# The end of a gated linear recurrence: order of the last weight unit, the output gating and the norm's root

## The diff under test

The last unit of the input projection (unit 31, the gate of head 7) goes behind the head sums and the sums of squares on TensorE. VectorE gates unit 30 behind the last level's copies. The squares go by bank; VectorE multiplies the outputs of each head by the norm's weights and the gate ahead of the root (for head 7 by the weights alone), and the sums of squares and the root then stand in the outputs' own PSUM banks. Behind the root there is one product for each head. The projection's input is kept in `fxH` and `fxL` in place of `aH` and `aL`, which unit 31 still reads, and the input of the FFN behind it in `aH` and `aL`. ScalarE's conversion of unit 35, which needs unit 31's slot, comes at the end of its part. The diff, without the lists of semaphores and a changed signature:

```diff
@@ -74,7 +74,7 @@
 H_F, H_Q, H_Z0, H_IV, H_Z1 = 0, 8, 16, 17, 25
 H_OWNER = "v" * 32
 H_PAIRS = (17, 19, 21, 23)
-LEVEL_AT = {18: 0, 20: 1, 22: 2, 24: 3, 26: 4, 27: 5, 29: 6, 30: 7, 31: 8}
+LEVEL_AT = {18: 0, 20: 1, 22: 2, 24: 3, 26: 4, 27: 5, 29: 6, 30: 7}
 POWERS_AT = {16: 0, 18: 1, 20: 2, 22: 3, 24: 4, 26: 5, 27: 6, 29: 7}
 DECAYS_AT = {20: 1, 21: 2, 23: 3, 25: 4, 27: 5, 28: 6, 30: 7}
 V_LOW_AT = {}
@@ -565,7 +565,7 @@
         def acts(tag):
-            return (fxH[:], fxL[:]) if tag in ("ffn1", "ffn2") else (aH[:], aL[:])
+            return (fxH[:], fxL[:]) if tag in ("second", "ffn2") else (aH[:], aL[:])
         def V(name, i=0):
             return vec[:, VEC[name] + i:VEC[name] + i + 1]
@@ -714,12 +714,13 @@
                     pe.wait_ge(S("drained_" + who), drained(who, g - MM_BANKS))
                 return g % MM_BANKS
-            def feature_tile(u, g, t0, ready):
+            def feature_tile(u, g, t0, ready, tag=None):
                 (wh, wl), b = weights(u), bank(g)
+                xh, xl = acts(tag)
                 for k in range(KT):
                     pe.wait_ge(S(ready[0]), ready[1] + k + 1)
-                    m = mm3(ps[:, b, 0:TT - t0], wh[:, k, :], wl[:, k, :], aH[:, k, t0:TT], aL[:, k, t0:TT],
+                    m = mm3(ps[:, b, 0:TT - t0], wh[:, k, :], wl[:, k, :], xh[:, k, t0:TT], xl[:, k, t0:TT],
                             k == 0, k == KT - 1)
                 m.then_inc(S("w_used"), 1)
@@ -994,9 +995,9 @@
             def project(u0, g0, nth, t0):
-                feature_pair(u0, g0, t0, ("mix_split", nth * KT))
+                feature_pair(u0, g0, t0, ("mix_split", nth * KT), "second")
                 for m in range(2, KT):
-                    feature_tile(u0 + m, g0 + m, t0, ("mix_split", nth * KT))
+                    feature_tile(u0 + m, g0 + m, t0, ("mix_split", nth * KT), "second")
             def project_halves():
@@ -1016,7 +1017,7 @@
             def hgrn_in():
                 ready = ("norm_h", KT)
                 feature_pair(U_H, G_H, TM, ready)
-                for j in range(2, H_UNITS):
+                for j in range(2, H_UNITS - 1):
                     if j in H_PAIRS:
                         token_pair(U_H + j, G_H + j, ready)
                     elif j - 1 not in H_PAIRS:
@@ -1046,24 +1047,25 @@
                             m.then_inc(S("lev_s"), 1)
             def hgrn():
-                pe.wait_ge(S("lev_a"), 4 * 8 + 2)
+                level(8)
                 for h in range(8):
+                    if h in (0, 2):
+                        pe.wait_ge(S("lev_a"), 4 * 8 + h // 2 + 1)
                     o = ps[:, 4 + h // 2, (h % 2) * T:(h % 2 + 1) * T]
                     v0, v1 = [ivt[:, tt, h * P:(h + 1) * P] for tt in range(2)]
                     mm(o[:, 0:P], v0, hA[:, h, 0, :])
                     mm(o[:, P:T], v0, hX[:, h, :], True, False)
                     m = mm(o[:, P:T], v1, hA[:, h, 1, :], False, True)
-                    if h == 3:
+                    if h % 2:
                         m.then_inc(S("hg_o"), 1)
-                m.then_inc(S("hg_o2"), 1)
-                pe.wait_ge(S("drained_v"), drained("v", G_HO - 1))
                 for j in range(4):
-                    if j % 2 == 0:
-                        pe.wait_ge(*once(("hg_sq", "hg_sq2")[j // 2]))
-                    m = mm(ps[:, j, :], C("ones"), dif[:, 0, j * 512:(j + 1) * 512])
+                    pe.wait_ge(S("hg_sq"), j + 1)
+                    pe.wait_ge(S("hg_pz"), 2 * j + 2)
+                    m = mm(ps[:, 4 + j, :], C("ones"), dif[:, 0, j * 512:(j + 1) * 512])
                     if j == 1:
                         m.then_inc(S("hg_ss"), 1)
                 m.then_inc(S("hg_ss2"), 1)
+                feature_tile(U_H + H_UNITS - 1, G_H + H_UNITS - 1, TM, ("norm_h", KT))
             def ffn(tag, u0, g0, first, c0):
                 d0 = drained("v", g0 - 1)
@@ -1686,7 +1688,7 @@
             def hgrn_in():
                 nc.scalar.preload_act_table_set(EXP_TANH)
-                for j in range(H_UNITS):
+                for j in range(H_UNITS - 1):
                     now = ps[:, (G_H + j) % MM_BANKS, 0:T]
                     if j == 11:
                         logarithms(3)
@@ -1749,16 +1751,23 @@
             def hgrn():
                 nc.scalar.preload_act_table_set(LOG_EXP)
                 meta_high()
-                for i in range(2):
-                    act.wait_ge(*once(("hg_o", "hg_o2")[i]))
-                    func(dif[:, 0, i * 1024:(i + 1) * 1024], ps[:, 4 + 2 * i:6 + 2 * i, :].rearrange("p a b -> p (a b)"), ACT.Square,
-                         ("hg_sq", "hg_sq2")[i])
+                for j in range(4):
+                    act.wait_ge(S("hg_o"), j + 1)
+                    func(dif[:, 0, j * 512:(j + 1) * 512], ps[:, 4 + j, :], ACT.Square, "hg_sq")
+                second = lambda k0, k1: mix_high("mix_x", KT + k0, range(k0, k1), TM, "second")
                 for i in range(2):
                     act.wait_ge(*once(("hg_ss", "hg_ss2")[i]))
-                    r = dif[:, 1, i * 1024:(i + 1) * 1024]
-                    func(r, ps[:, 2 * i:2 * i + 2, :].rearrange("p a b -> p (a b)"), ACT.Ln, scale=1.0 / P, bias=eps[:, 0:1])
+                    r = ps[:, 4 + 2 * i:6 + 2 * i, :].rearrange("p a b -> p (a b)")
+                    func(r, r, ACT.Ln, scale=1.0 / P, bias=eps[:, 0:1])
                     func(r, r, ACT.Exp, ("hg_rs", "hg_rs2")[i], scale=-0.5)
-                mix_high("mix_x", KT, range(KT), TM)
+                    second(2 * i, 2 * i + 2)
+                second(4, 5)
+                nc.scalar.preload_act_table_set(EXP_TANH)
+                second(5, 6)
+                act.wait_ge(S("z_biased"), 1)
+                func(fZ[:, 7, :], ps[:, (G_HO - 1) % MM_BANKS, 0:T], ACT.Tanh, "z_th", scale=0.5)
+                second(6, 8)
+                ahead(U_HO - 1)
             def ffn(u0, g0, first, c0):
                 d0 = drained("v", g0 - 1)
@@ -2258,7 +2267,7 @@
                     if j in H_PAIRS:
                         m = j - H_IV
                         drain_pair(G_H + j, [ivt[:, :, (m + i) * P:(m + i + 1) * P] for i in range(2)], ROW["iv"] + m * P)
-                    elif j - 1 not in H_PAIRS and j < H_UNITS - 1:
+                    elif j - 1 not in H_PAIRS and j < H_UNITS - 2:
                         m = 0 if j == H_Z0 else j - H_Z1 + 1
                         twice_gated(G_H + j, fZ[:, m, :], "z_th", m)
                     if j in LEVEL_AT and LEVEL_AT[j] < 8:
@@ -2313,18 +2322,48 @@
                 for j in range(2):
                     dve.wait_ge(S("lev_s"), 4 * 8 + j + 1)
                     step(nc.vector.tensor_copy(hX[:, 4 * j:4 * j + 4, :], ps[:, 4 + j, :].rearrange("p (h w) -> p h w", h=4)), "lev_a")
-                twice_gated(G_H + H_UNITS - 1, fZ[:, 7, :], "z_th", 7)
+                twice_gated(G_H + H_UNITS - 2, fZ[:, 6, :], "z_th", 6)
+                head = lambda h: ps[:, 4 + h // 2, (h % 2) * T:(h % 2 + 1) * T]
+                weighted = fQ[:, 7, :]
+                for h in range(KT):
+                    if h % 2 == 0:
+                        dve.wait_ge(S("hg_sq"), h // 2 + 1)
+                    if h < 7:
+                        stt(fZ[:, h, :], head(h), V("hnorm", h), fZ[:, h, :], ALU.mult, ALU.mult, "hg_pz")
+                    else:
+                        ts(weighted, head(h), V("hnorm", h), None, ALU.mult, sem="hg_pz")
                 meta_low()
-                for h in range(KT + 1):
-                    at = slice(h * T, (h + 1) * T)
-                    if h in (0, 4):
-                        dve.wait_ge(*once(("hg_rs", "hg_rs2")[h // 4]))
-                        half = slice(h * T, (h + 4) * T)
-                        tt(dif[:, 1, half], dif[:, 1, half], ps[:, 4 + h // 2:6 + h // 2, :].rearrange("p a b -> p (a b)"), ALU.mult)
-                    if h < KT:
-                        stt(mixT[:, h, TM:TT], dif[:, 1, at], V("hnorm", h), fZ[:, h, :], ALU.mult, ALU.mult, "mix_x")
-                    if h >= 1:
-                        mix_low(KT + h, h - 1, TM)
+
+                def scaled(h):
+                    tt(fZ[:, h, :], fZ[:, h, :], head(h), ALU.mult, "mix_x")
+
+                def low_part(h):
+                    dve.wait_ge(S("mix_hi"), KT + h + 1)
+                    tt(fxL[:, h, TM:TT], mixT[:, h, TM:TT], fxH[:, h, TM:TT].bitcast(F32), ALU.subtract, "mix_split")
+
+                dve.wait_ge(*once("hg_rs"))
+                scaled(0)
+                scaled(1)
+                low_part(0)
+                scaled(2)
+                low_part(1)
+                scaled(3)
+                last = ps[:, (G_HO - 1) % MM_BANKS, 0:T]
+                dve.wait_ge(S("w_used"), used_by(G_HO - 1))
+                ts(last, last, V("z_b", 7), None, ALU.add, sem="z_biased")
+                dve.wait_ge(*once("hg_rs2"))
+                scaled(4)
+                low_part(2)
+                scaled(5)
+                low_part(3)
```

(16 more changed lines are left out.)

## The program it belongs to

```python
def hgrn2_layer(h, w_in, b_in, lb, head_norm, w_out):
    b_, s_, _ = h.shape
    proj = h @ w_in + b_in
    fp, iv, qp, z = jnp.split(proj, 4, axis=-1)
    logf = jnp.log(lb + (1.0 - lb) * jax.nn.sigmoid(fp))
    k = (1.0 - lb) * jax.nn.sigmoid(-fp)
    q = jax.nn.silu(qp)
    o = hgrn2_chunkwise(heads(q, HGRN_HEADS), heads(k, HGRN_HEADS), heads(iv, HGRN_HEADS), heads(logf, HGRN_HEADS))
    o = rms_norm(o.transpose(0, 2, 1, 3), head_norm.reshape(HGRN_HEADS, HGRN_HEAD_DIM)).reshape(b_, s_, HGRN_W)
    return (o * jax.nn.silu(z)) @ w_out
```

## Baseline

| | |
|---|---|
| Time, median of 3 (range) | 1021.97 us (1018.9 to 1022.35) |
| The profiled execution: its time; its span | 1020.65 us; 1018.8 us |
| TensorE matmul busy | 968.7 us (95%) |
| VectorE, ScalarE, GpSimd busy | 462.1, 535.4, 652.0 us |
| Stretch 360 to 370 us: TensorE, VectorE, ScalarE busy; granted clock | 8.47, 7.34, 6.54 of 10 us; 1.00 |
| Stretch 370 to 380 us: the same | 6.06, 4.26, 6.80 of 10 us; 0.97 |
| Stretch 380 to 390 us: the same | 9.64, 7.67, 5.36 of 10 us; 0.86 |

### Profiler output for the unedited kernel

One profiled execution on the slowest core, in us unless ns is written; L12 is line 12 of the kernel. 1 busy time (PEld: TensorE's weight loads), 2 busy tenths in 40 slices (PEclk: granted clock), 3 DMA queues, 4 the chain that ended last, 5 costly groups with the idle time before them and its releaser, 6 DMA issues.

```text
span 1018.8 us, 23115 instructions
## 1 busy us (share of the span) xinstructions
PE 968.7 (95%) x9040; PEld 927.5 (91%) x9040; DVE 462.1 (45%) x836; ACT 535.4 (53%) x787; POOL 652.0 (64%) x276
## 2 busy tenths in 40 slices
PE   4999999999889979999999999999999999999997
PEld 4988787899889969999999989999998989999996
DVE  5246423766566556333331124464384753334112
ACT  6576654666644667444434437666421664444441
POOL 2885324377699916777787866554313479888782
PEclk9998999999899999999999999999999999999999
DMA  8644122244432413555555553433002246555551
GB/s 336 208 152 140 64 84 83 84 148 163 145 124 84 126 61 125 167 185 171 179 169 177 172 166 125 130 119 97 10 4 86 64 163 208 185 186 185 186 176 54
DMA packets 39041, 139.79 MB, mean 137 GB/s; under 512 B 4272, under 2 KB 5552, under 8 KB 38832
## 3 DMA queue, kind: packets, MB, share of 16 engines
q1 hardware_dynamic: 38960, 138.62, 41.2%
HBM read 137.55 MB, written 1.05 MB: 136 GB/s over the span
## 4 chain that ended last, share of the span: by engine, by line
PE 56%; issue 25%; POOL 15%; DVE 2%; ACT 1%; DMA 1%; POOLq 0%; SPq 0%; ACTq 0%; DVEq 0%
PE ps L698 55%; POOL wlo L632 14%; DVE qkl L1930 1%; DVE hT L1966 1%; DMA ring<-in_stream 1%; ACT whi L1512 1%; POOL rN L673 0%; POOL dif L656 0%; DVE aL L1976 0%; DVE wlo L1930 0%; PE ps L1245 0%; POOL dif L657 0%; ACT rstd L1438 0%; SPq L603 0%; POOLq L641 0%
## 5 line engine op out<-in xcount | busy, mean ns | idle before, releaser
L632 POOL TENSOR_TENSOR wlo<-ring,whi 128x1024 fp32r<-128x1024 f32 x251 | 606.7, 2437 | 322.4 <-ACT whi L1512 304.2
L1512 ACT ACTIVATE whi<-ring 128x1024 fp32r<-128x1024 f32 x253 | 266.7, 1060 | 189.4 <-PE ps L698 153.2
L698 PE MATMUL ps<-aH,whi 128*128 128x256 f32 (+1 forms) x760 | 223.5, 294 | 15.0 <-DVE aL L1976 5.6
L698 PE MATMUL ps<-fxH,whi 128*128 128x256 f32 (+1 forms) x768 | 219.4, 286 | 2.8 <-POOL wlo L632 2.4
L698 PE MATMUL ps<-fxH,wlo 128*128 128x256 f32 (+1 forms) x768 | 218.9, 285 | 0.0
L698 PE MATMUL ps<-fxL,whi 128*128 128x256 f32 (+1 forms) x768 | 218.5, 284 | 0.0
L698 PE MATMUL ps<-aL,whi 128*128 128x256 f32 (+1 forms) x760 | 217.7, 286 | 0.0
L698 PE MATMUL ps<-aH,wlo 128*128 128x256 f32 (+1 forms) x760 | 217.7, 286 | 0.0
L698 PEld LDWEIGHTS ps<-aH,whi 128*128 128x128 f32 x760 | 146.5, 193 | 22.0 <-issue 12.8
L698 PEld LDWEIGHTS ps<-fxH,whi 128*128 128x128 f32 x768 | 144.9, 189 | 3.7 <-POOL wlo L632 3.1
L698 PEld LDWEIGHTS ps<-aL,whi 128*128 128x128 f32 x760 | 146.2, 192 | 0.3 <-issue 0.2
(11 more groups left out here) (359 smaller groups left out, 1433.3 us busy)
## 6 DMA issues: line engine op xcount, KB each, us to landing
ring<-in_stream SPq DMA_DIRECT2D x253, 512.0 KB, 3.9
cst<-in_cst SPq DMA_DIRECT2D x1, 1325.0 KB, 12.8
xT<-in_x SPq DMA_DIRECT2D x4, 272.0 KB, 3.8
out<-hT SPq DMA_DIRECT2D x4, 256.0 KB, 2.4
row<-in_row SPq DMA_DIRECT2D x1, 898.0 KB, 9.6
cst<-in_cst SPq DMA_DIRECT2D x1, 640.0 KB, 10.3
mat<-in_mat SPq DMA_DIRECT2D x1, 576.0 KB, 13.6
vec<-in_vec SPq DMA_DIRECT2D x1, 135.0 KB, 3.6
```

The costliest lines, as they stand in the source:

```text
L632: nc.gpsimd.tensor_tensor(wlo[:, s, :], ring[:, s, :], whi[:, s, :].bitcast(F32), ALU.subtract).then_inc(S("w_split"), 1)
L698: return nc.tensor.matmul(out, lhsT, rhs, start=start, stop=stop, skip_group_check=True)
L1512: nc.scalar.activation(whi[:, v % SLOTS, :], ring[:, v % SLOTS, :], ACT.Copy).then_inc(S("w_high"), 1)
```

## On the chip

The kernel needs nearly the same time, 0.48% less.

The kernel with the change took 1013.12 us (median of six runs, 1012.32 to 1017.55). Six runs of the kernel before, the three known ahead and three more beside the change, have their median at 1018.5 us (1015.14 to 1022.35). The ratio is 0.9952, with a 95% interval of 0.993 to 0.9974: faster by half a per cent, 5.4 us between the medians. The forecast was 4.8 us less than 1021.97, that is 1017.2 with a range from 1014.0; the difference came near the forecast, the time lies under the range.

A forecast was written before the change was run, and what follows sets the result against it. TensorE was taken as the engine everything follows, standing idle where the change acts. Earlier head sums (3.4 us) plus a shorter VectorE chain (1.6), less about 0.3, took 1021.97 to 1017.2 us, range 1014.0 to 1020.0.

The forecast's parts named there:

- the level that the gain was taken from: Whole kernel: the time before, 1021.97 us, from which the forecast subtracted its gain to expect 1017.2 us.
- The sum of 4.7 us: Changed stretch: 3.4 us from earlier head sums plus 1.6 from VectorE's shorter chain, with about 0.3 us going back.
- Head sums 3.4 us earlier: TensorE after the last level: head sums start near 361.9 instead of 365.4, through earlier VectorE products and a half-copy wait.
- The last unit in TensorE's idle time: TensorE ahead of the projection: the last weight unit's 2.8 us falls into time TensorE stood idle.
- The chain behind the root 1.6 us shorter: VectorE, first logarithm to the end of the projection's input: 11.5 us for 13.1, with one product per head.
- 0.3 us back from ScalarE's late conversion: ScalarE just ahead of the residual: converting unit 35 and loading its table late gives back about 0.3 us.
- The rest of the kernel shifts: Code outside the changed stretch: it only moves in time, with no gain or loss counted.
- The clock as the way to a slower kernel: First projection pair: short waits lower TensorE's clock, four tiles take 9 us, time near 1026 us; slower given 0.07.

## Afterwards

### Why the prediction came near in its sum and was wrong in its time

**The main cause of the gain.** The stretch from the end of the last level's exponential to GpSimd's split of the first weight unit that waits for the projection takes 27.16 us, before 32.59: 5.43 us less. Of these, 4.10 us are the earlier head sums and 1.38 the shorter chain on VectorE behind the root, and 0.05 us went back. Undoing one half loses about half: with the last weight unit put back ahead of the last level on TensorE the stretch took 29.91 us, with the products of before put back behind the root 29.83. With VectorE's gate of the unit ahead of the last one moved and nothing else, in the kernel before, it took 31.70. The kernel gained 0.48% (0.26 to 0.70), 5.4 us between the medians; against the median of 31 later runs of the kernel before, 1017.43 us, it is 4.3 us.

**The failed step: the level that the gain was taken from.** The prediction took 4.8 us from 1021.97 us, the median of three runs, and held a range of 1014.0 to 1020.0. The gain came; the level did not. Six runs of the kernel before have their median at 1018.5 us, 31 more at 1017.43, and the predicted ratio on 1018.5 would have been 1013.7 us beside the measured 1013.12. The level of a run hangs on TensorE's clock in stretches that the change doesn't touch: in the first trace of the kernel before the clock was 0.74 from 90 to 110 us and the norm ahead of the layer began at 228.14 us; in a second trace of the same kernel it was 0.91, and the norm began at 224.48. 31 runs of the same kernel lie between 1014.8 and 1021.91 us, a spread of 7 us. The table of before showed it: three runs from 1018.9 to 1022.35, a span of 3.5 us, over two thirds of the gain that was sought.

The Trainium skill's page "TensorE: Matmul & The Clock Gate" (section "What's actually happening") says that the number of matmuls at the lower level differs between runs of one kernel, there at the kernel's start. The two traces of the kernel before show the like in its middle, with 0.74 and 0.91 in the same code.

**The sum of 4.7 us: near, in part by luck.** The prediction added 3.4 us of earlier head sums and 1.6 of a shorter chain, took 0.3 off and put the rest of the kernel at nothing. Measured were 4.10, 1.38, 0.05 and a loss of 0.86, together 4.57 us. The terms missed by up to 0.9 us, and the misses nearly cancel.

**Head sums 3.4 us earlier: they came, but the step gave them to the wrong cause and was mis-sized.** They were 4.10 us earlier. VectorE's products of the last level started 2.29 us earlier, as said (2.4). They took 1.22 us where they had taken 2.24, as they now start ahead of GpSimd's split of a weight unit and not inside it; the 0.3 us that the prediction left for that was too little. The head sums' wait for half of the copies gave 0.8 us. But the prediction had all this from VectorE's order and that wait. With VectorE's order alone, in the kernel before, the products were as early and as short, and the head sums came only 0.91 us earlier, as TensorE had the last weight unit to do ahead of the last level. With the unit put back in the changed kernel the head sums started 2.29 us later. So over half of the 4.10 us needs the unit out of the way, and its move is worth more than the filled idle time that the prediction saw in it.

**The last unit in TensorE's idle time: right for TensorE.** The 3.94 us of idle time ahead of the projection are gone, and the unit's 2.8 us cost nothing there: from the first logarithm to the last low part it takes 11.74 us with the unit behind the sums of squares and 11.73 with it put back. With it put back 2.22 us of idle time returned.

**The chain behind the root 1.6 us shorter: near.** 11.74 us from the first logarithm to the last low part, before 13.12, predicted 11.5. With the products of before put back into the changed kernel it took 13.82, so moving them is worth 2.1 us. That this is 0.7 more than the 1.38 can be the last unit's bias and gate, which VectorE now has behind the root; this is worked out from the difference, and no run has it alone.

**0.3 us back from ScalarE's late conversion: not so.** From the last low part to the split took 3.95 us, before 3.90.

**"The rest of the kernel shifts": wrong.** The first FFN took 0.86 us longer. Its down projection runs at 126.9 ns a matmul in place of 125.3, over 528 matmuls 0.85 us. The other buffers alone, put into the kernel before, bring that pace; six more waits on TensorE don't. So the change is worth 5.43 less 0.86, 4.57 us, 0.45%, which lies inside the measured interval. The changed kernel's trace is 1.79 us longer behind that FFN too, with a fall of the clock (0.96 for 1.00 from 600 to 640 us). Traces with such a fall take 411.5 to 411.9 us from there to the end, traces without one 409.9 to 410.1, and a kernel without the change's buffers had one. All four traces with these buffers had one, though, so that the buffers make it likelier is neither shown nor ruled out.

**The clock as the way to a slower kernel: did not come.** From 370 to 380 us the granted clock is 1.00. It was the kernel before that had a fall in its projection pair (0.86 from 380 to 390 us), where it cost nothing, as the pair waited for VectorE: from the last low part to the split it took 3.90 us, and 3.95 with the change. With the last unit put back, or with the old products behind the root, TensorE stood idle for 2.22 and 2.44 us, the clock fell, and 0.47 and 0.58 us went that way.

### What to carry to other kernels

Work that nothing waits for yet belongs behind the start of a long chain of other engines, not ahead of it; here the last weight unit cost 2.3 us ahead of the head sums and nothing on TensorE behind them. To start an engine's work earlier helps only as far as the next engine is free for it: VectorE's products 2.29 us earlier and 1 us shorter gave 0.91 us while TensorE had the unit ahead of them. Multiply by what is known before a root or a reciprocal is there, so that one product is left behind it; that was worth 2.1 us here. Before a gain of half a per cent is taken from a time, look at the spread of that time: forecast the difference from the trace, and give the range the spread of the level, here 7 us for a gain of 5.

### What the runs showed of the hardware that was not expected

- VectorE's products of 128x1024 took 2.24 us with GpSimd's split beside them (358.40 to 360.79 us) and ended 1.08 us behind it; started ahead of the split they took 1.22. The Trainium skill's page "SBUF — State Buffer" (section "SBUF: two separate sides") says that VectorE, with two inputs in SBUF, and a GpSimd operation that reads SBUF share a pair of ports, which one of them holds for its whole instruction. The trace agrees: 1.08 us behind the split's end is nearly all of the 1.22.
- Matmuls of 128x272 followed each other at 125.3 ns in four kernels and at 126.9 in four others, where another pair of buffers had held the FFN's input; the FFN's gate and up stage has the same pace in both.
- One kernel's executions spread over 7 us with the clock that was granted in stretches of the same code: 0.74 or 0.91 from 90 to 110 us.
